# One hybrid decoder layer on eight cores: key, value, gate and convolution projections inside the 16 chunk steps, another order of weights, and a reordered last part

**Trace summary.** The page is one execution under the profiler, slowest core; times in us unless marked ns, Lnnn a source line. Parts: engine busy times, 40 slices in busy tenths (PEclk is TensorE's granted clock), DMA queues, the critical chain, the costliest instruction groups (busy, mean ns, idle before and its releaser), DMA issues.

```text
span 936.2 us, 16116 instructions; the slowest of 8 cores (930.0 to 936.2 us)
## 1 busy us (share of the span) xinstructions
PE 836.7 (89%) x5012; PEld 439.9 (47%) x5081; DVE 571.6 (61%) x979; ACT 332.3 (35%) x767; POOL 220.2 (24%) x267
## 2 busy tenths in 40 slices
PE   0697998888898869999899999999999998999994
PEld 0343544454554434455454545445454464454442
DVE  3564233588888667765556657556665645656764
ACT  2433235653454445532121221121121132447453
POOL 1000025743553122111020200202000002365564
PEclk9998999999999989999999999999999999899998
DMA  7750245237176921131251340615119051011212
GB/s 197 186 155 13 34 83 90 78 105 170 47 170 171 163 76 46 52 84 46 46 91 46 67 114 16 121 46 113 45 41 163 1 91 45 23 47 59 81 68 91
DMA packets 18867, 79.15 MB, mean 85 GB/s; under 512 B 2770, under 2 KB 3538, under 8 KB 14562
## 3 DMA queue, kind: packets, MB, share of 16 engines
q0 software_dynamic: 4464, 29.91, 18.6%
q1 hardware_dynamic: 14322, 48.21, 17.2%
HBM read 94.97 MB, written 13.08 MB: 115 GB/s over the span
## 4 chain that ended last, share of the span: by engine, by line
PE 70%; DVE 12%; issue 5%; DMA 5%; ACT 5%; POOL 2%; DVEq 1%; ACTq 0%; POOLq 0%; SPq 0%
PE psum L343 67%; DVE arena L954 2%; DMA arena<-w_in 2%; DMA arena<-sC 2%; DMA arena<-xT 1%; DVE arena L1151 1%; PE psum L544 1%; ACT arena L849 1%; ACT arena L789 1%; DVE psum L1047 1%; DVE arena L1048 1%; DVE psum L1044 1%; POOL arena L1459 1%; DVE arena L1075 0%; DVE arena L1043 0%
## 5 line engine op out<-in xcount | busy, mean ns | idle before, releaser
L343 PE MATMUL psum<-arena 128*128 128x512 bf16 (+6 forms) x4359 | 803.0, 341 | 49.0 <-DVE arena L954 19.1
L343 PEld LDWEIGHTS psum<-arena 128*128 128x128 bf16 (+1 forms) x4428 | 398.6, 99 | 420.7 <-issue 67.2
L874 ACT ACTIVATE arena<-psum 128x512 f32<-128x512 f32 (+2 forms) x160 | 81.8, 514 | 297.2 <-PE psum L343 283.1
L1139 DVE TENSOR_TENSOR arena<-arena,psum 128x512 f32<-128x512 f32 x240 | 160.3, 685 | 38.5 <-PE psum L343 38.2
L1176 DVE TENSOR_TENSOR arena<-arena,psum 128x512 bf16<-128x512 f32 (+2 forms) x160 | 92.3, 584 | 132.6 <-ACT arena L874 130.8
L1389 POOL DMA_DIRECT2D arena<-w_down x8 | 4.4, 546 | 281.5 <-DVE arena L1131 152.9
L849 ACT ACTIVATE arena<-arena 128x1024 bf16<-128x1024 f32 x45 | 47.3, 1051 | 49.5 <-POOL arena L1459 39.9
L1459 POOL TENSOR_TENSOR arena<-arena 128x512 f32<-128x512 f32 (+1 forms) x38 | 48.0, 1284 | 12.3 <-DVE arena L1248 11.7
L1151 DVE SCALAR_TENSOR_TENSOR arena<-arena 128x1024 bf16<-128x1024 f32 x30 | 44.7, 1489 | 8.6 <-PE psum L343 3.4
L954 DVE SCALAR_TENSOR_TENSOR arena<-arena 128x512 bf16<-128x512 f32 (+3 forms) x64 | 31.9, 570 | 23.1 <-ACT arena L672 23.1
L860 ACT ACTIVATE arena<-psum 128x1024 bf16<-128x1024 bf16 x30 | 30.3, 1015 | 41.6 <-PE psum L544 41.6
(11 more groups left out here) (191 smaller groups left out, 566.9 us busy)
## 6 DMA issues: line engine op xcount, KB each, us to landing
arena<-w_up POOLq DMA_DIRECT2D x8, 1024.0 KB, 13.1
arena<-w_down POOLq DMA_DIRECT2D x8, 1024.0 KB, 10.9
arena<-sC SPq DMA_DIRECT2D x16, 512.0 KB, 3.8
yT<-arena SPq DMA_DIRECT2D x15, 512.0 KB, 2.6
arena<-xT SPq DMA_DIRECT2D x6, 1024.0 KB, 7.7
arena<-xR SPq DMA_DIRECT2D x3, 2048.0 KB, 13.0
arena<-gscr SPq DMA_DIRECT2D x16, 256.0 KB, 4.4
sCo<-arena SPq DMA_DIRECT2D x8, 512.0 KB, 2.7
```

The costliest lines, as they stand in the source:

```text
L343: inst = pe.matmul(out, l, r, start=(i == 0), stop=(i == len(pairs) - 1))
L874: act.activation(out=rtmp[i % 2][:, 0:n], in_=Pf(banks.of('up', fb, fc, tb))[:, 0:n], func=AF.Relu).then_inc(*ACT.up('relu', i))
L1139: dve.tensor_tensor(out=xr(t)[:, hs], in0=xr(t)[:, hs], in1=Pf(banks.of(*key, t, half)), op=ALU.add).then_inc(*DVE.up('out', *key, t, half))
```

**Old kernel.**

| | before |
|---|---|
| median of 3 runs | 940.09 us (938.52 to 987.87) |
| the profiled execution's own time | 937.79 us |
| its span, slowest core | 936.2 us (cores 930.0 to 936.2) |
| PE busy | 836.7 us (89%) |
| DVE busy | 571.6 us (61%) |
| ACT busy | 332.3 us (35%) |
| POOL busy | 220.2 us (24%) |
| mean granted TensorE clock of the slowest core | 0.977 |
| chain that ended last, by engine | PE 70%, DVE 12%, issue 5%, DMA 5%, ACT 5%, POOL 2% |

**Computes.**

```python
h = rmsnorm(x, norm_mix);  z = h @ w_in       # columns: q|k|v|og (4 heads x 128 each), gates i,f, conv B|C|u (4 x 128 each)
lf = log_sigmoid(fg + b_f);  ig = ig + b_i
h, C, n, m = mlstm_chunkwise(q, k, v, ig, lf, C0, n0, m0)    # recurrent over chunks
hm = rms(h per head) * mh_norm * sigmoid(og)
yc = B * dwconv3_causal(C * u)
x += concat(hm, yc) @ w_out
x += relu(rmsnorm(x) @ w_up)**2 @ w_down      # 1024 -> 4096 -> 1024
x += sigmoid(rmsnorm(x) @ w_ple_gate) * (p @ w_ple_proj)
y = rmsnorm(x)
```

**Patch.** In the first part only q of all blocks, k of blocks 0 and 1, v of chunks 0 to 2 and one convolution block stay; the other k and v projections go into the list that is spread by width over the 48 places of the 16 steps, together with output gates and convolutions. The k results are moved out of PSUM by ScalarE instead of VectorE. x of block 1 is requested ahead of wq; `sums0(4)` comes ahead of `normed(0, 3)`, and `ones0(3)` and `ones0(4)` ahead of the gates of blocks 2 to 4. The convolution weights go to slots 12, 4, 12 and 8, the output-gate weight to slots 0 to 3, each requested when its place is free. The work for the samples is one step later. In the last part the down projection of block 4 comes behind that of row 0, the squares of block 4 are taken in one instruction, its gate work is split over two turns, ScalarE scales `wpp`, and row 14 is finished in halves on VectorE.

```diff
+def conv(c, tb):
+    return [('cv', c, tb, jj) for jj in (1, 2, 0)]
+def heads(kind, tb, hs=range(4)):
+    return [(kind, tb, h) if kind == 'k' else (kind, h, tb) for h in hs]
+def values(*cs):
+    return [('v', c) for c in cs]
+FRONT_CONV = conv(0, 0)
 def dense_slots():
-    names = [('og', h, tb) for tb in range(NB) for h in range(4)]
-    names += [('cv', c, tb, jj) for c in range(4) for tb in range(NB) for jj in (1, 2, 0)]
+    names = values(16) + heads('k', 4) + heads('og', 0) + conv(0, 1) + values(3) + heads('k', 2, (0, 1)) + conv(0, 2) + values(4) + heads('k', 2, (2, 3))
+    names += conv(0, 3) + values(5) + heads('k', 3) + conv(0, 4) + values(6) + heads('og', 1) + conv(1, 0) + values(7) + conv(1, 1) + values(8) + heads('og', 2, (0,))
...
+    names += heads('og', 4) + conv(3, 0) + conv(3, 1) + conv(3, 2) + conv(3, 3) + conv(3, 4)
+    total = sum(width_of(name) for name in names)
-            edges.append((i + share) * TC)
+            edges.append((i + share) * total / NT)
-        CONV_SLOT = [0, 3, 8, 11]
+        CONV_SLOT = [12, 4, 12, 8]
 (TensorE, first part)
             ones0(0)
             gates(0)
-            q_proj(0)
-            k_proj(0)
+            q_proj(0, [0])
             ones0(1)
+            q_proj(0, [1, 2, 3])
+            front(heads('k', 0))
             gates(1)
-            q_proj(1)
+            q_proj(1, [0])
             ones0(2)
-            k_proj(1)
+            q_proj(1, [1, 2, 3])
+            front(heads('k', 1))
+            ones0(3)
             gates(2)
+            ones0(4)
             q_proj(2)
-            v_proj(0)
-            ones0(3)
-            v_proj(1)
-            ones0(4)
             gates(3)
             gates(4)
-            q_proj(3)
+            front(values(0))
             ... gt
-            q_proj(4)
-            k_proj(2)
+            front(values(1, 2))
             ... gl
-            k_proj(3)
+            q_proj(3, [0, 1])
             ... gc
-            k_proj(4)
-            v_proj(2)
+            q_proj(3, [2, 3])
             ... gq
-            v_proj(3)
-            v_proj(4)
+            q_proj(4)
+            front(FRONT_CONV)
 (TensorE, last part)
-            down_last([6, 7])
             for s in range(NR + 2):
                 if s < NR:
                     down_rows([6, 7], s)
+                    if s == 0:
+                        down_last([6, 7])
                     if s >= 1:
                         turned(2, s - 1)
...
-                if s == 4:
-                    gate_last()
+                if s in (4, 5):
+                    gate_last(range(4 * s - 16, 4 * s - 12))
 (VectorE, first part)
             sums0(1)
-            k_out(0)
             normed(0, 1, range(8), rst0[1])
             sums0(2)
             normed(0, 2, range(8), rst0[0])
-            k_out(1)
             sums0(3)
+            sums0(4)
             normed(0, 3, range(8), rst0[1])
-            sums0(4)
             normed(0, 4, range(8), rst0[0])
 (VectorE, output projection)
-                if t >= 4 and t % 3 == 1:
-                    reduced((t - 4) // 3)
                 if t >= 1:
                     normed_rows(1, t - 1)
+                if t in (7, 10, 13):
+                    reduced((t - 7) // 3)
 (VectorE, end)
+            for half in range(2):
+                hs = slice(half * 512, half * 512 + 512)
+                gated_ple(512, ('gr', 14, half), ('pr', 14, half))
+                dve.wait_ge(*DVE.now())
+                dve.tensor_tensor(out=xr(14)[:, hs], in0=xr(14)[:, hs], in1=ut[(nu[0] - 1) % 4], op=ALU.add).then_inc(*DVE.up('xr', 3, 14, half))
+            final_rows(13)
+            dve.wait_ge(*POOL.at('rr', 3, 14))
+            for half in range(2):
+                dve.scalar_tensor_tensor(out=xr(14)[:, hs], in0=xr(14)[:, hs], scalar=rsr[:, 2, 14:15], in1=gF[:, hs], ...)
 (GpSimd)
-            pool.wait_ge(*k['xa0'].at('x'))
+            pool.wait_ge(*k['xa1'].at('x'))
             pool.dma_start(out=wq[:, 0:2]...)
             pool.dma_start(out=wq[:, 2:4]...)
-            pool.wait_ge(*k['xa1'].at('x'))
             pool.dma_start(out=wk...)
...
+            def freed(slots):
+                for c, name in ((1, ('k', 3, 3)), (2, ('cv', 0, 4, 0)), (3, ('v', 15))):
+                    if SLOT_OF[name] in slots:
+                        pool.wait_ge(*PE.at(*name))
+                        load_conv(c)
+                for half, name in ((1, ('cv', 1, 4, 0)), (0, ('og', 3, 4))):
+                    if SLOT_OF[name] in slots:
+                        pool.wait_ge(*PE.at(*name))
+                        pool.dma_start(out=wo[:, half]..., in_=w_out[...])
 (SyncE)
-            sp.wait_ge(*k['wq0'].at('w'))
             x_half(1, 0)
             x_half(1, 1)
-            sp.wait_ge(*k['wk'].at('w'))
+            sp.wait_ge(*k['wq1'].at('w'))
             x_half(2, 0)
             x_half(2, 1)
-            sp.wait_ge(*k['wv'].at('w'))
+            sp.wait_ge(*k['wk'].at('w'))
             x_half(3, 0)
```

More of the change, by code:

```diff
@@ L146 @@
 DENSE = dense_slots()
+SLOT_OF = {name: s for s, names in enumerate(DENSE) for name in names}
 UP7 = [4, 0, 1, 2, 3]
@@ L364, in gates, with q_proj @@
                     group(Pf(7)[0:NS, 128:136], [(hT[:, kc, SEQ:TC], wg[:, kc, :]) for kc in range(8)], 'g1')
-            def q_proj(tb):
-                for h in range(4):
+            def q_proj(tb, hs=range(4)):
+                for h in hs:
                     b = bank('front', ACT, 'q', tb, h)
@@ L372, in q_proj, with dense_group @@
                     group(Pf(b)[:, 0:WIDTH[tb]], [(wq[:, h, kc, :], hT[:, kc, cols(tb)]) for kc in range(8)], 'q', tb, h)
-            def k_proj(tb):
-                for h in range(4):
-                    b = bank('front', DVE, 'k', tb, h)
-                    pe.wait_ge(*k['wk'].at('w'))
[L378 to L388, removed]
+            def dense_group(name, ring):
+                n = width_of(name)
+                if name[0] == 'k':
+                    _, tb, h = name
+                    b = bank(ring, ACT, *name)
+                    pe.wait_ge(*k['wk'].at('w'))
+                    pe.wait_ge(*DVE.at('h', 0, tb, 7))
+                    group(Pf(b)[:, 0:n], [(wk[:, h, kc, :], hT[:, kc, cols(tb)]) for kc in range(8)], *name)
+                    return
+                if name[0] == 'v':
+                    c = name[1]
+                    b = bank(ring, ACT, *name)
+                    pe.wait_ge(*k['wv'].at('w'))
+                    m = NS if c == 16 else 128
+                    group(Pf(b)[0:m, :], [(hT[:, kc, c * 128:c * 128 + m], wv[:, kc, :]) for kc in range(8)], *name)
+                    return
+                if name[0] == 'og':
+                    _, h, tb = name
+                    b = bank(ring, ACT, *name)
+                    pe.wait_ge(*k['wog'].at('w'))
+                    w = slot(h)
+                    cs = cols(tb)
+                else:
+                    _, c, tb, jj = name
+                    b = bank(ring, ACT if jj == 1 else DVE, *name)
+                    pe.wait_ge(*k['wc%d' % c].at('w'))
+                    w = slot(CONV_SLOT[c] + jj)
+                    cs = ccols(tb)
+                group(Pf(b)[:, 0:n], [(w[:, kc, :], hT[:, kc, cs]) for kc in range(8)], *name)
@@ L390, in pe_program, with front, dense @@
+            def front(names):
+                for name in names:
+                    dense_group(name, 'front')
+            def dense(i, place):
+                for name in DENSE[3 * i + place]:
+                    dense_group(name, 'dense')
             pe.wait_ge(*POOL.at('ident'))
@@ L635, in gate_rows, with gate_last @@
                     group(Pf(b), [(hT[:, kc, tok(t)], wgp[:, kc, half * 512:half * 512 + 512]) for kc in range(8)], 'gr', t, half)
-            def gate_last():
+            def gate_last(fos):
                 pe.wait_ge(*DVE.at('h', 2, 4, 7))
-                for fo in range(8):
+                for fo in fos:
                     fs = slice(fo * 128, (fo + 1) * 128)
@@ L689, in rs0, with q_out @@
                 ln_exp(0, tb, rst0[tb % 2][:, 0:WIDTH[tb]])
-            def q_out(tb):
+            def q_out(tb, hs=range(4)):
                 n = min(WIDTH[tb], SEQ - START[tb])
-                for h in range(4):
+                for h in hs:
                     act.wait_ge(*PE.at('q', tb, h))
@@ L710, in act_program, with front, dense @@
+            def front(names):
+                for name in names:
+                    dense_out(name)
+            def dense(i, place):
+                for name in DENSE[3 * i + place]:
+                    dense_out(name)
             squares0(0)
@@ L712, in act_program @@
             squares0(1)
-            q_out(0)
+            q_out(0, [0])
             rs0(1)
+            q_out(0, [1, 2, 3])
             squares0(2)
-            q_out(1)
+            front(heads('k', 0))
+            q_out(1, [0])
             rs0(2)
+            q_out(1, [1])
             squares0(3)
-            q_out(2)
```

(100 more changed lines are left out.)

175 lines of the change are left out of this document (88 added, 87 removed).

**Effect.** New time over old: 0.9611, so faster.

The changed kernel takes 901.76 us (median of 4 runs, 900.23 to 902.38); the kernel before took 938.52 us in the same comparison (median of 3 runs, 935.56 to 940.09). The ratio is 0.9611, with a 95% interval of 0.9577 to 0.9644: 3.9% faster, some 37 us. The profiled execution took 900.23 us, with a span of 898.7 us. Runs in which the cores of one die had a lower granted clock than the others are left out of every figure from here on.

What follows compares the result with a forecast made beforehand. TensorE was taken to bound every stage, with only its idle time and slow clock to gain: first part 5, chunk steps 14, last part 5, end 3, clock 4, sum 31 us; 940 - 31 gives 909 us, range 888 to 932.

Steps and rivals of the forecast that it cites:

- Chunk steps: 14 us: Chunk steps: moved projections and VectorE's lighter load bring late answers under cover; half of 28.3 us TensorE idle gained, 14 us.
- about a fifth more dense work per step: Chunk steps: the work moved in from the first part makes about a fifth more dense TensorE work per step.
- The late answers ahead of the back-transposes: Chunk steps: TensorE's 11.4 us wait for VectorE ahead of the back-transposes comes under cover, within the 14 us.
- VectorE relieved in the steps: Chunk steps: VectorE, busy 138.4 of 198 us, loses key copies and spreads its convolutions over more steps, within the 14 us.
- Opening part: 5 us: First part: earlier x and block 4 sums end a wait, lost value groups reopen part of it; 5 us gained.
- the wait of 15.4 us: First part: a 15.4 us wait ended because block 4's sums no longer stand behind block 3's norm.
- Last part: 5 us: Start of the last part: block 4's down projection fills the wait for the first normed row, 5 us gained.
- end: 3 us: End of the last part: row 14 in halves on VectorE, without the GpSimd add, 3 us gained.
- the slow matmuls behind that wait: Clock evidence: after an idle stretch 16 matmuls took 5.76 us where 15 at full clock took 3.40, some 2 us each time.
- The clock term of 4 us: TensorE's clock: two fewer idle stretches followed by a slow clock, some 2 us each, 4 us gained.
- The other side: Ahead of the chunk steps: TensorE waits some 33 us for scans and late weights, ending about 942 us; within 2%: chance 0.25.

**Why the prediction was right, and where it was not.**

The forecast was 909 us, from 888 to 932; the kernel took 901.8. The direction and the range held, but some of the reasons failed. Of the 31 us that the forecast added up, the stages that it named gave 23.4; 12.3 us came from a stage that it did not count. That 909 is as near as it is to 901.8 is in part luck.

**The main cause.** The largest part of the gain, 20.0 of 35.7 us (medians of the cores), is made before the output rows, and it hangs on the order of the opening part: the last block of x is normed at 71.9 us instead of 89.7. Each block's norm waits for column sums on TensorE, and those had stood behind whole groups of projections; VectorE's own work up to there is 40.1 us. With the old order alone put back (column sums behind the projection groups, on TensorE, ScalarE and VectorE) the kernel took 920.3 us and normed the last block at 90.5 us; with the key results moved by VectorE again 914.6 us and 80.8; with the old order of requests for x and the weights 909.7 us and 78.8. These losses of 18.5, 12.8 and 7.9 us come to more than the 20.0 us together, as each delays the same chain of norms, so they don't add up to a share each. The second part, 11.1 us, is the order of VectorE in the output projection and the MLP: with it alone put back the kernel took 912.9 us. The third, 6.0 us, is the last part: with it put back whole the kernel took 907.8 us.

The projections inside the chunk steps, after which the change is named, are the smallest part. With the other key and value projections back in the opening part, and all else as changed, the kernel took 905.1 us where the kernel before took 937.0 beside it: 32 of the 37 us are there without them. What they give depends on the order: with the old order of the opening part, opening part and steps together take only 2.4 us less than before, although the projections are spread over the steps.

**Chunk steps: 14 us from the moved projections.** Idle time of TensorE in the steps fell from 22.1 to 11.4 us, 10.7 instead of 14. With the key and value projections back in the opening part it was 18.5, so 7.1 of the 10.7 are theirs; the other 3.6 were not isolated. But the kernel with them in the opening part took 905.1 us, only 3.3 more than 901.8, as 6.3 us are given back in the first output rows: VectorE still has convolution results in PSUM when TensorE is through with the steps, and TensorE waits 4.24 us for them, against 0.40 with the projections in the opening part and 2.34 in the kernel before. The step of the prediction that failed is that cover inside the steps is gain at the end; it left out what TensorE meets behind them. Whether TensorE meets it because it comes earlier, or because six convolution blocks instead of five stand in the last three steps, was not separated. The amount of moved work was put a little low: it was called about a fifth more dense work per step, and the widths of the list grew by 32%, TensorE's busy time in the steps by 24%. The late answers ahead of the back-transposes did come under cover, as forecast: their waits fell from 11.4 to 4.6 us.

**VectorE relieved in the steps.** The prediction put down part of the steps' gain to the key copies that VectorE loses. With the copies on VectorE again the idle time in the steps did not change (11.1 against 11.4 us); the kernel took 12.8 us more, and the opening part alone 11.9, where four copies made the norm of the next block wait for four groups of TensorE.

**Opening part: 5 us.** Its idle time fell by 7.0 us, near the term, though 43 us of length and seven value groups went with it. The reason given for it was misread: the wait of 15.4 us put down to the sums of block 4 is the wait from time 0 for the sums of block 0, and it is still there with 16.1 us. The sums of block 4 had cost a wait of 1.95 us, as TensorE's timeline of the kernel before shows:

```profile
15.39 1.62 PE L343 MATMUL psum<-arena 128*128 128x384 f32 x2 [15.39 <-DVE arena L965]
...
85.94 1.27 PE L343 MATMUL psum<-arena 128*128 128x144 f32 x34 [1.95 <-DVE arena L965]
```

So the term came out near its size by a reason that was not the real one. A wait's longest entry has a time of its own, and the timeline gives it.

**Last part: 5 us, end: 3 us.** The wait for the first normed row, 5.45 us in the kernel before, is gone, as forecast; with the last part put back the stretch up to that row took 5.6 us more. The rest of the last part became 3.4 us longer, with new waits of 1.4 and 1.6 us for the next normed rows, and the end gave 1.2 us where 3 were counted. Putting the whole last part back cost 6.0 us, against the 8 of the forecast; the rest of the last part then took 129.6 us, 1.6 less than in the changed kernel and 1.8 more than before, and where the 1.8 come from stays open.

**Not in the sum: output projection and MLP, 12.3 us.** This is the term that the prediction put at nothing. The change moves four reductions of the sample state behind row norms and one block norm ahead of a group of residual additions; with that alone undone the kernel took 912.9 us, 11.1 more. The trace of the kernel before had it: a 7.09 us wait of TensorE for a row norm that stood behind a reduction, which waited 5.14 us for GpSimd, which had waited 15.20 us for a load. The prediction quoted the slow matmuls behind that wait for the price of a slow clock, and did not ask what released it. The clock term of 4 us was of the right size: TensorE's busy time fell by 3.1 us.

**The other side.** It was that 33 us of new waits for the gate scans and for late weights take the whole gain. The first chunk waits 2.8 us in all on the slowest core, and on no core of the changed kernel did TensorE wait more than 1.7 us at a time for a weight.

**What to carry to other kernels.**

Where a norm needs column sums from TensorE, those sums are a link of a chain over three engines, and one short matmul placed behind four projection groups can hold up the norm of the next block for the time of all four; here the old order cost 18.5 us. Give such links the first place in each engine's program, put copies that need a later matmul behind them, or on another engine, and only then fill the gaps with dense work. For each long wait ask what its releaser was itself waiting for, down to the first instruction that the waiting work does not need; moving that one was worth 11.1 us here. Before counting a gain inside a loop, look at what stands behind the loop's end. And take a change of many parts apart: here the orders gave most of the gain, and the part that looked largest 3.3 us.

**What the runs showed of the hardware.**

After a wait of 4.24 us, 32 matmuls of 512 columns took 9.87 us, where 16 at the full clock took 3.62. The granted clock was 0.50 (1.2 of 2.4 GHz) from 287.87 to 292.50 us and 1.00 from 297.50 on, and 0.89 over that stretch of 26 us:

```profile
287.87 9.87 PE L364 MATMUL psum<-arena 128*128 128x512 bf16 x32 [4.24 <-DVE arena L1087]
297.57 0.39 PE L497 MATMUL psum<-arena 128*128 128x128 bf16 x4
297.79 3.62 PE L364 MATMUL psum<-arena 128*128 128x512 bf16 x16
```

So a wait in front of dense work cost 4.24 us and 2.6 us more (9.87 less twice 3.62). The Trainium skill, page "TensorE: Matmul & The Clock Gate", Part 1, describes a gate that passes half of the clock pulses after idleness and all of them once TensorE is busy; the trace agrees in kind, with 0.50 behind the wait and 1.00 later.

In the 401.5 us of the MLP, with no wait, the granted clock was 1.00 on all eight cores at once.

In the kernel before, the loads of the sample state (sC, 512 KB each) took a median of 16.1 us to land beside the weight loads from 300 to 345 us (the DMA engines were 0.90 busy from 307 to 338), against a median of 3.8 us over all 16 requests.
